# A hybrid decoder layer on eight cores: three places of a hand-written order of work are changed

## The chip, the cores and the metric

The kernel runs on the 8 cores of one Trainium2 chip. Each core computes its own part and writes to no other core. The metric is device microseconds of the slowest core, the median over several executions.

## What is computed

One layer of a hybrid decoder, in float32. The prompt has 2048 tokens, the decoding batch 8 sequences of 8 new tokens; the model width is 1024.

```python
z = rmsnorm(x, w_pre_mix) @ w_in          # columns split among the head groups
# group A (8 heads, dk=32, dv=64): gated linear recurrence
log_a = log_sigmoid(lr_g @ gla_gate_up + gla_gate_b) / 16
S_t = diag(a_t) S_{t-1} + k_t^T v_t;  o_t = q_t S_t      # exact, chunk by chunk
# group B (8 query heads, 2 kv heads, hd=64): window of 128 keys, ALiBi, learned sink
h = x + rmsnorm(concat(A, B) @ w_out, w_post_mix)
f = rmsnorm(h, w_pre_ffn)
h = h + rmsnorm((silu(f @ w_gate) * (f @ w_up)) @ w_down, w_post_ffn)
h = h + sigmoid(h @ w_ple_gate) * (p @ w_ple_proj)
```

The outputs are the new hidden states of prompt and decoding tokens, the recurrent states and the last 128 keys and values of both.

## The kernel before

Each core owns 256 tokens of the prompt (tiles 0 and 1, of 128) and one decoding sequence (the tile called SMP, of 8 tokens). Because the recurrence needs the state at the start of the core's own tokens, each core also walks through the 14 tiles of 128 tokens ahead of them (PRE = 14, the prefix tiles), which cost every core the same.

**The order is written out by hand.** The function schedule (below) fills the list ORDER with items such as ("unit", 12) or ("p1b", 5). Each engine's program walks through the whole list and does its own part of each item, or nothing. What is ahead of an item in the list is ahead of it on each engine that has a part in both; between engines only semaphores order the work.

**Weights** come in units of 8 blocks of 128x128 (512 KB, one DMA issued by SyncE into one of 6 slots). ScalarE rounds a unit into its large half (item wh, L1073, a copy of 128x1024), VectorE subtracts to get the small half (item wl, L1461, written over the raw weights), TensorE runs 24 matmuls, three for each block (item unit, L1971), and VectorE takes the result out of PSUM (item evict, L1479). The two halves of unit n+2 are made at unit n. A unit waits for its own small half (semaphore w_lo) and for nothing else of VectorE.

**The prefix tiles** run in the loop over j. For tile j: p1a, eight pairs of matmuls that give the tile's keys and the low-rank input of the decay gate (L2039); p1lr, ScalarE scales that input into lr_s (L1173); p1b, TensorE transposes it (L2044), ScalarE copies it to lr_t (L1178), VectorE subtracts to make the low part of lr_t (L1593); p1c, one matmul gives the gate (L2051), which waits for L1593; p1l and p1la, ScalarE and VectorE make its logarithm, split in two parts (L1182 to L1189, L1582 to L1589); p1d, TensorE sums it over tokens (L2057, L2062), ScalarE takes the exponential (L1189), VectorE makes the decayed keys kt (L1601). The statistics of two tiles (p1sq, p1rs, p1rv, L1168, L1162 to L1164, L1570 to L1578) are made together in the odd tiles. Tile j's p1c is TensorE's first item of step j+1, its p1d comes in step j+2 (j+1 for the sums of the tile before). Beside this run the steps of the window attention ("swa": scores L2131 and L1686, exponentials L1265, the normalising multiplications of GpSimd L1023, the transpositions L2189 and their copies L1273, the values L2213).

**What follows** is a loop over x. It starts with a last unit and the decoding tile's ten steps (one per x): GpSimd subtracts gate sums for each of three levels (diff, L949 and L950), ScalarE takes the exponential (lev, L1225), VectorE multiplies it into keys and queries (decay, L1655 and L1660), TensorE multiplies these (level, L2118). All of it waits until kt of the 14th tile is there. At x = 1 ScalarE and VectorE split six tiles of kt (ktx, L1413 and L1861). From x = 3 on TensorE multiplies the prefix keys with the inputs, 28 half tiles (p2, L2094 for those in plain float32, L2091 for the 12 in halves, whose inputs are split by ScalarE, L1420, and VectorE, L1867). Levels of all tiles share four buffers: GpSimd's diff waits until decay of the level four before it has been done. The output projection, the feed-forward layer and the last gate follow.

Of the kernel before, what the change touches and what calls it, by code (L numbers as in the profile page):

```python
# [38 lines left out]
PRE = (SEQ - PT) // P  # L39
# [156 lines left out]
LEAD = 2  # L196

XT_RING, XK_RING = 3, 4
EARLY_XK = XK_RING - 1
P2_AHEAD = 2  # L200
OWN_LR = LR_PAD + LOW_RANK
# [16 lines left out]
def add(*item):  # L218
    ORDER.append(item)


def slot(n, between=None, ahead=True, late=None, final=None, behind=False):

    if n + LEAD < NU and ahead and n + LEAD not in DIRECT:
        if behind:
            add("wh", n + LEAD)
        else:
            add("split", n + LEAD)
    if late is not None:
        add("late", late)  # L230
    if n + RING - 1 < NU:
        add("load", n + RING - 1)
    add("unit", n)
    if between:
        add(between, 0)
    if final:
        for m in finished(n):
            add("sq", final, m)
    add("evict", n)
    if behind:  # L240
        add("wl", n + LEAD)


# [28 lines left out]
def schedule():  # L272
# [12 lines left out]
    unit = 0  # L285
    for j in range(len(UNITS_AT)):
        n = j - Z_AFTER
        if j == 0:
            add("load", 2)
            add("p1load", 3)  # L290
            add("load", 3)
            add("p1load", 4)
            add("p1loadk", 2)
            add("load", 4)
            add("p1loadk", 3)
            add("load", 5)
            for i in range(3):
                add("p1a", i)
            for k in range(HB):
                add("sp", "X", k)  # L300
            add("split", 0)
            add("unit", 0)
            for k in range(HB, KM):
                add("sp", "X", k)
            add("split", 1)
            for k in range(KM):
                add("sq", "X", k)
                add("sum", "X", k)
            add("unit", 1)
            add("p1sq", 0)  # L310
            add("wh", 2)
            add("p1sq", 1)
            add("p1rs", 0)
            add("p1rv", 0)
            add("wl", 2)
            add("mean", "X", 0)
            add("mean", "X", 1)
            add("gprep")
            add("split", 3)
            add("p1lr", 0)  # L320
            add("p1b", 0)
            add("root", "X")
            add("gate", 0)
            add("evict", 0)
            add("evict", 1)
            add("p1sq", 2)
            unit = 2
            continue
        if j == 1:
            add("load", 6)  # L330
        if j > 1 and j + 3 < PRE:
            add("p1load", j + 3)
        if j + 3 < PRE:
            add("p1loadk", j + 3)
        if PRE - 3 <= j < PRE:
            add("p2load", j + 3 - PRE)
        if j < PRE:
            add("p1lr", j)
        if 0 <= j - 1 < PRE:
            add("p1c", j - 1)  # L340
        if 0 <= j - 2 < PRE:
            add("p1d", j - 2)
        if 0 <= j - 1 < PRE:
            add("p1l", j - 1)
        beside(3 * j)
        if 0 <= j - 1 < PRE:
            add("p1la", j - 1)
        for i in range(UNITS_AT[j]):
            if i:
                beside(3 * j + 1)  # L350
                add("p1b", j)
            slot(unit, behind=True)
            unit += 1
        if 1 <= n <= 4:
            add("gate", n)
        beside(3 * j + 1)
        if 2 <= j < PRE:
            add("p1b", j)
        if j + 2 < PRE:
            add("p1sq", j + 2)  # L360
        if j % 2 and j + 2 < PRE:
            add("p1rs", (j + 1) // 2)
        if j % 2 and j + 2 < PRE:
            add("p1rv", (j + 1) // 2)
        if 2 <= j and j + 1 < PRE:
            add("p1a", j + 1)
        beside(3 * j + 2)
# [7 lines left out]
    j = state_units = half_at = 0  # L375
# [161 lines left out]
def build(nc, A, O):  # L537
    ctx = ExitStack()
    with ctx:
# [400 lines left out]
        def _(gp):  # L940
# [22 lines left out]
            def ends(t):  # L963
                wait(gp, a_eg.sem, a_eg.at(t, 0))
                stop = tokens(t).stop
                TT(gend[:, :, :], z[:, ZG:ZG + 2, stop - 1:stop],
                   cols[:, C_GN:C_GN + 1].rearrange("p (a b) -> p a b", a=1).broadcast_to([P, 2, 1]), ALU.mult
                   ).then_inc(p_gend.sem, 1)
# [35 lines left out]
            def decoding_tile(s):  # L1004
                t = SMP
                if s == 0:
                    begin(t)
                    diff(t, 0)
                    diff(t, 1)
                    ends(t)  # L1010
                elif s == 1:
                    diff(t, 2)
                elif s == 3:
                    keys(t)
                    diagonal(t)
                elif s == 4:
                    queries(t)
# [40 lines left out]
        def _(act):  # L1058
# [253 lines left out]
            def decoding_tile(s):  # L1312
                t = SMP
                if s == 0:
                    for m in range(4):
                        act.wait_ge(*evicted(GROUPS[("zsq", m)]))
                    act.wait_ge(*evicted(GROUPS[("zsk", 0)]))
                    A_(sqd[:, :].rearrange("p (m i) -> p m i", m=4), zs(t, ZSQ, ZSQ + 4), ACT.Copy).then_inc(a_q.sem, 1)
                    act.wait_ge(kc_in, 32)
                    for g in range(2):  # L1320
                        A_(kdec[rows(g), g, P:P + DT], zsk[rows(g), tokens_x(t)], ACT.Copy).then_inc(a_q.sem, 1)
                    lev(t, 0)
                    lev(t, 1)
                elif s == 2:
                    diagonal(t)
                    ends(t)
                    lev(t, 2)
                elif s == 3:
                    values(t)
                    act.wait_ge(v_max.sem, v_max.at(t, 4))  # L1330
                    A_(scd[:], scd[:], ACT.Exp, bias=st_dec[:, 1:2], accum_out=st_dec[:, 3:4]).then_inc(a_exp.sem, 1)
                    A_(st_dec[:, 4:5], st_dec[:, 2:3], ACT.Exp).then_inc(a_exp.sem, 1)
                elif s == 5:
                    by_token(t)
                    act.wait_ge(v_den.sem, v_den.at(t, 2))
                    A_(scd[:], scd[:], ACT.Copy, scale=st_dec[:, 7:8]).then_inc(a_norm, 1)
                elif s == 7:
                    act.wait_ge(t_pt.sem, t_pt.at(t, 1))
                    n = 2 * 4 * DT
                    A_(ptd[:, 0, :], ps[:, 4, 0:n], ACT.Copy).then_inc(a_pt.sem, 1)  # L1340
                    A_(ptd[0:DT, 1, :], ps[0:DT, 4, P:P + n], ACT.Copy).then_inc(a_pt.sem, 1)
                elif s == 9:
                    act.wait_ge(t_os, 1)
                    A_(mix[:, 0:4, tokens(t)], ps[:, 0, 0:4 * DT].rearrange("p (j i) -> p j i", j=4), ACT.Copy
                       ).then_inc(a_os, 1)
                    out_window(t)
# [108 lines left out]
        def _(dve):  # L1455
# [341 lines left out]
            def decoding_tile(s):  # L1797
                t = SMP
                if s == 0:
                    masked_queries(t)  # L1800
                elif s == 1:
                    decay(t, 0)
                    decay(t, 1)
                elif s == 2:
                    dve.wait_ge(t_sc.sem, t_sc.at(t, 1))
                    V.tensor_tensor(scd[:], ps[0:2 * 4 * DT, 4, 0:P + DT], bias_dec[:], ALU.add).then_inc(v_sc.sem, 1)
                    dve.wait_ge(v_sc.sem, v_sc.at(t, 1))
                    V.reduce_max(st_dec[:, 0:1], scd[:], AX.X).then_inc(v_max.sem, 1)
                    dve.wait_ge(v_max.sem, v_max.at(t, 1))
                    V.tensor_tensor(st_dec[:, 5:6], st_dec[:, 0:1], sink_dec[:], ALU.max).then_inc(v_max.sem, 1)  # L1810
                    dve.wait_ge(v_max.sem, v_max.at(t, 2))
                    V.tensor_scalar(st_dec[:, 1:2], st_dec[:, 5:6], -1.0, None, ALU.mult).then_inc(v_max.sem, 1)
                    V.tensor_tensor(st_dec[:, 2:3], sink_dec[:], st_dec[:, 5:6], ALU.subtract).then_inc(v_max.sem, 1)
                elif s == 3:
                    decay(t, 2)
                elif s == 4:
                    denominators(t)
                elif s == 5:
                    for l in range(LD):
                        put_level(t, l)  # L1820
                elif s == 7:
                    update(t)
# [626 lines left out]
```

## Time and profile before

| what | us |
|---|---|
| median of the runs shown (496.37 to 497.83) | 497.1 |
| the profiled execution | 496.26 |
| its span, on the slowest core (core 2) | 494.5 |
| spans of cores 0, 1, 3, 4, 5, 6, 7 | 492.8, 494.4, 494.2, 491.2, 493.5, 493.1, 493.7 |

The span runs from the first to the last instruction of a core; 1.8 us of the execution's own time lie outside it. In the rows below PE is TensorE, DVE VectorE, ACT ScalarE, POOL GpSimd. A row of a timeline gives the start in us from the span's start, the duration, the engine, the line, the operation, output and inputs, the number of instructions merged, and in brackets how long the engine stood idle ahead of it and what ended the wait. Where x2 or more instructions are merged, the duration is that of all of them. Neighbouring instructions of one engine overlap a little.

### The profile page before, as it was taken

How to read it: one execution, taken by the hardware profiler on the slowest of the kernel's cores; microseconds unless marked ns; L12 is line 12 of the kernel's file. 1: busy time of each engine (PE TensorE's matmuls, PEld its weight loads, DVE VectorE, ACT ScalarE, POOL GpSimd, SP SyncE). 2: the span in 40 equal slices, each digit the busy share in tenths (PEclk: the TensorE clock that was granted, in tenths of full speed). 3: DMA queues.
4: the chain of work that ended last, by engine and by line, in shares of the span. 5: the costliest groups of instructions: out<-in, count | busy, mean ns of one | idle time of the engine just before them, and what ended most of it. 6: DMA issues, size and time to landing. Idle time of an engine off the chain costs nothing.

```text
span 494.5 us, 8890 instructions; the slowest of 8 cores (491.2 to 494.5 us)
## 1 busy us (share of the span) xinstructions
PE 473.0 (96%) x3454; PEld 436.5 (88%) x3454; DVE 328.2 (66%) x640; ACT 261.0 (53%) x521; POOL 39.1 (8%) x65
## 2 busy tenths in 40 slices
PE   6889999999979899999999999999999999999996
PEld 5679887878977788889997999999999999999896
DVE  2478668736757538678967897777777754343693
ACT  2496576654855453216766764455445444545462
POOL 0000000300204115400200000000000000101000
PEclk9999999999999989999999999999999999999999
DMA  8999775857313433324674455655555555566441
GB/s 206 331 295 317 223 244 162 233 152 212 106 47 90 128 103 98 117 87 151 151 221 129 141 168 185 177 178 182 186 185 179 182 186 179 179 182 181 151 131 44
DMA packets 29082, 84.02 MB, mean 170 GB/s; under 512 B 4144, under 2 KB 7120, under 8 KB 29040
## 3 DMA queue, kind: packets, MB, share of 16 engines
q1 hardware_dynamic: 29040, 83.45, 55.5%
q8 instruction: 27, 0.44, 0.4%
q14 instruction: 15, 0.12, 0.1%
HBM read 82.09 MB, written 1.47 MB: 169 GB/s over the span
## 4 chain that ended last, share of the span: by engine, by line
PE 74%; DVE 9%; ACT 9%; DMA 4%; issue 2%; SPq 2%; POOL 0%; DVEq 0%; ACTq 0%
PE ps L1971 48%; PE ps L2094 7%; PE ps L2039 4%; PE ps L1950 4%; DMA x<-in_x 3%; DVE wl L1461 2%; PE ps L2118 2%; ACT wh L1073 1%; ACT sc L1265 1%; PE ps L1933 1%; ACT xk_raw L1168 1%; PE ps L2091 1%; DMA xk<-in_x_tok 1%; PE ps L2131 1%; PE ps L2213 1%
## 5 line engine op out<-in xcount | busy, mean ns | idle before, releaser
L1971 PE MATMUL ps<-xh,wh 128*128 128x264 f32 (+1 forms) x576 | 165.7, 288 | 2.4 <-DVE wl L1461 2.4
L1971 PE MATMUL ps<-xl,wh 128*128 128x264 f32 (+1 forms) x576 | 164.3, 285 | 0.0
L1971 PE MATMUL ps<-xh,wl 128*128 128x264 f32 (+1 forms) x576 | 164.1, 285 | 0.0
L1461 DVE TENSOR_TENSOR wl<-w_raw,wh 128x1024 fp32r<-128x1024 f32 x100 | 123.2, 1233 | 60.2 <-ACT wh L1073 60.1
L1073 ACT ACTIVATE wh<-w_raw 128x1024 fp32r<-128x1024 f32 x100 | 105.5, 1056 | 86.1 <-PE ps L1971 73.5
L1971 PEld LDWEIGHTS ps<-xh,wh 128*128 128x128 f32 x576 | 108.5, 188 | 3.3 <-DVE wl L1461 3.1
L1971 PEld LDWEIGHTS ps<-xl,wh 128*128 128x128 f32 x576 | 108.5, 188 | 0.1
L1971 PEld LDWEIGHTS ps<-xh,wl 128*128 128x128 f32 x576 | 108.1, 188 | 0.0
L2039 PE MATMUL ps<-klw,xt_raw 128*128 128x272 f32 x224 | 54.1, 395 | 3.9 <-ACT klw L1399 2.7
L2039 PEld LDWEIGHTS ps<-klw,xt_raw 128*128 128x128 f32 x224 | 41.5, 191 | 13.3 <-ACT klw L1399 3.5
L1971 PE MATMUL ps<-gh,wh 128*128 128x264 f32 x176 | 50.1, 285 | 0.0
L1971 PE MATMUL ps<-gh,wl 128*128 128x264 f32 x176 | 50.0, 284 | 0.0
L1971 PE MATMUL ps<-gl,wh 128*128 128x264 f32 x176 | 49.9, 284 | 0.0
L2094 PE MATMUL ps<-kt,xk 128*128 128x256 f32 x176 | 42.1, 393 | 0.0
L2094 PEld LDWEIGHTS ps<-kt,xk 128*128 128x128 f32 x176 | 33.6, 196 | 5.1
L1971 PEld LDWEIGHTS ps<-gh,wl 128*128 128x128 f32 x176 | 33.2, 188 | 0.0
L1971 PEld LDWEIGHTS ps<-gl,wh 128*128 128x128 f32 x176 | 33.1, 188 | 0.0
L1971 PEld LDWEIGHTS ps<-gh,wh 128*128 128x128 f32 x176 | 33.1, 188 | 0.0
L1032 POOL TENSOR_TENSOR ssq<-ssq,sq 128x264 f32<-128x264 f32 x6 | 4.6, 759 | 214.7 <-ACT sq L1119 214.7
L1601 DVE SCALAR_TENSOR_TENSOR kt<-ps,tok_stat,soft 128x256 f32<-128x256 f32 x14 | 6.8, 483 | 20.0 <-ACT soft L1189 20.0
L1023 POOL TENSOR_TENSOR sc<-sc,st 128x1024 f32<-128x1024 f32 x4 | 7.6, 1922 | 128.7 <-DVE st L1709 128.7
L1950 PE MATMUL ps<-mix,w_raw 128*128 128x264 f32 x64 | 14.8, 389 | 1.2 <-ACT mix L1392 1.2
(263 smaller groups left out, 656.6 us busy)
## 6 DMA issues: line engine op xcount, KB each, us to landing
w_raw<-in_w SPq DMA_DIRECT2D x106, 512.0 KB, 4.7
xk_raw<-in_x_tok SPq DMA_DIRECT2D x14, 512.0 KB, 6.8
xk<-in_x_tok SPq DMA_DIRECT2D x28, 256.0 KB, 2.9
xt_raw<-in_x_ch SPq DMA_DIRECT2D x13, 512.0 KB, 5.1
x<-in_x SPq DMA_DIRECT2D x2, 784.0 KB, 12.8
kl_raw<-in_w_kl SPq DMA_DIRECT2D x4, 272.0 KB, 7.5
out_y<-x SPq DMA_DIRECT2D x8, 132.0 KB, 1.9
xt_raw<-in_x_ch SPq DMA_DIRECT2D x2, 256.0 KB, 6.4
```

What stands on the lines that cost most here:

```text
L1023: TT(probs, probs, lane(st[:, 8, :], HEADS).broadcast_to([P, HEADS, P]), ALU.mult).then_inc(p_norm.sem, 1)
L1073: A_(wh[i % LARGE][:], w_raw[n % RING], ACT.Copy).then_inc(w_hi, 1)
L1168: A_(xk_raw[s][:], xk_raw[s][:], ACT.Square, accum_out=ss[:, i:i + 1]).then_inc(a_ssq, 1)
L1265: A_(sc[:, :, m, g, :], sc[:, :, m, g, :], ACT.Exp, bias=st[:, 3, i:i + 1], accum_out=st[:, 5, i:i + 1]).then_inc(a_exp.sem, 1)
L1461: V.tensor_tensor(wl[s][:], w_raw[s], wh[(SPLIT_COUNT[n] - 1) % LARGE][:].bitcast(f32), ALU.subtract).then_inc(w_lo, 1)
L1601: V.scalar_tensor_tensor(kt[:, i, :], ps[:, p1_bank(i), 0:GK], rs2[:, i:i + 1], soft[s][:], ALU.mult, ALU.mult).then_inc(v_kt, 1)
L1933: mm = MM(ps[:, g.bank, q * GK:q * GK + GK], o[a][:, k, q * P:q * P + P], w[b][:, at * 2 * P:at * 2 * P + 2 * P], start=(first and x_ == 0 ...
L1950: mm = MM(ps[:, g.bank, 0:N], w_raw[n % RING][:, at * P:at * P + P], x[:, k, OWN] if u.kind == "ple" else mix[:, k, :], start=first, stop= ...
L1971: mm = MM(out, w[a][:, at * P:at * P + P], o[b], start=(first and x_ == 0), stop=(last and x_ == 2), skip_group_check=True)
L2039: mm = MM(ps[:, b, 0:KL], xt[:, k * P:k * P + P], klw[:, k, :], start=(k == 0), stop=(k == KM - 1))
L2094: mm = MM(out, xk2[j % XK_RING][:, c * P:c * P + P], kt[:, i, :], start=(i == 0 and c % 2 == 0), stop=(i == PRE - 1), skip_group_check=True)
L2118: last = MM(level_bank(r_, l, w)[:, q * 2 * rt_:(q + 1) * 2 * rt_].rearrange("p (h i) -> p h i", h=2), kd[i % 4][rows(r_), q, 0:w], qd[i % ...
```

## The change

Three edits of the order. First, in prefix tiles 2 to 13 the item wl (small half of the unit two ahead) no longer follows the eviction, but comes after the tile's gate items, window step and p1b. Second, in tile 13 the item p1b (transposition, copy and subtraction) comes ahead of the tile's unit and not behind it. Third, in the decoding tile level 2 is made in the same step as levels 0 and 1: on GpSimd in step 0 ahead of ends (before: step 1), on ScalarE in step 0 (before: step 2), on VectorE in step 1 (before: step 3). No instruction is added or left out.

```diff
+EARLY_B = (13,)
+LOW_LAST = range(2, PRE)
...
-def slot(n, between=None, ahead=True, late=None, final=None, behind=False):
+def slot(n, between=None, ahead=True, late=None, final=None, behind=False, low=True):
...
     add("evict", n)
-    if behind:
+    if behind and low:
         add("wl", n + LEAD)
...
         if 0 <= j - 1 < PRE:
             add("p1la", j - 1)
+        if j in EARLY_B:
+            add("p1b", j)
         for i in range(UNITS_AT[j]):
             if i:
                 beside(3 * j + 1)
                 add("p1b", j)
-            slot(unit, behind=True)
+            slot(unit, behind=True, low=(j not in LOW_LAST))
             unit += 1
         if 1 <= n <= 4:
             add("gate", n)
         beside(3 * j + 1)
-        if 2 <= j < PRE:
+        if 2 <= j < PRE and j not in EARLY_B:
             add("p1b", j)
+        if j in LOW_LAST:
+            add("wl", unit - 1 + LEAD)
...
# GpSimd, decoding tile
                     diff(t, 0)
                     diff(t, 1)
+                    diff(t, 2)
                     ends(t)
-                elif s == 1:
-                    diff(t, 2)
...
# ScalarE, decoding tile
                     lev(t, 0)
                     lev(t, 1)
+                    lev(t, 2)
                 elif s == 2:
                     diagonal(t)
                     ends(t)
-                    lev(t, 2)
...
# VectorE, decoding tile
                 elif s == 1:
-                    decay(t, 0)
-                    decay(t, 1)
+                    for l in range(LD):
+                        decay(t, l)
...
-                elif s == 3:
-                    decay(t, 2)
```

## Rows read from the trace of the kernel before

**Rows 1.** The page's part 1: busy time and share of the span, slowest core (2).

```profile
PE 473.0 (96%) x3454; PEld 436.5 (88%) x3454; DVE 328.2 (66%) x640; ACT 261.0 (53%) x521; POOL 39.1 (8%) x65
```

**Rows 2.** The waits of TensorE, core 2: us in total, times, longest.

```profile
PE ps L2051 <- DVE lr_t L1593: 3.3, 4, 1.6
```

**Rows 3.** Timeline of TensorE, 93 to 146 us: start, us, what, wait and releaser.

```profile
93.79 0.39 PE L2051 MATMUL ps<-gate_r,lr_t 96*128 96x256 f32 x1 [0.57 <-DVE lr_t L1593]
...
98.62 1.06 PE L2189 MATMUL ps<-ident,sc 128*128 128x128 f32 x8 [0.18 <-ACT sc L1273]
...
138.84 0.39 PE L2051 MATMUL ps<-gate_r,lr_t 96*128 96x256 f32 x1 [1.59 <-DVE lr_t L1593]
...
143.35 1.06 PE L2189 MATMUL ps<-ident,sc 128*128 128x128 f32 x8
...
144.25 0.27 PE L2044 MATMUL ps<-ident,lr_s 128*96 128x128 f32 x1
...
145.45 0.38 PE L2051 MATMUL ps<-gate_r,lr_t 96*128 96x256 f32 x1 [0.93 <-DVE lr_t L1593]
```

**Rows 4.** Timeline of VectorE around the waits of rows 3.

```profile
136.91 0.42 DVE L1479 SCALAR_TENSOR_TENSOR og<-ps,rs 128x264 f32<-128x264 f32 x1
...
137.25 1.21 DVE L1461 TENSOR_TENSOR wl<-w_raw,wh 128x1024 fp32r<-128x1024 f32 x1
...
138.49 0.29 DVE L1593 TENSOR_TENSOR lr_t<-ps,lr_t 32x128 fp32r<-32x128 f32 x1
```

**Rows 5.** Timeline of ScalarE around the same waits.

```profile
94.81 0.30 ACT L1173 ACTIVATE lr_s<-ps,tok_stat 128x48 f32<-128x48 f32 x1 [3.35 <-DVE tok_stat L1578]
...
133.94 0.25 ACT L1178 ACTIVATE lr_t<-ps 96x128 fp32r<-96x128 f32 x1
...
142.14 1.07 ACT L1273 ACTIVATE sc<-ps 128x512 f32<-128x512 f32 x2
```

**Rows 6.** Timeline of VectorE and of TensorE in prefix tile 10.

```profile
118.25 1.41 DVE L1686 SCALAR_TENSOR_TENSOR sc<-dist,ps 128x256 f32<-128x256 f32 x4
...
121.19 1.13 PE L2131 MATMUL ps<-zsk,z 64*128 64x256 f32 x8
```

**Rows 7.** Timeline of TensorE at the decoding tile's levels.

```profile
162.91 0.25 PE L2118 MATMUL ps<-qd,kd 64*8 64x8 f32 x8 [1.50 <-DVE qd L1660]
...
163.23 0.36 PE L2091 MATMUL ps<-kth,xk2h 128*128 128x256 f32 x1
```

**Rows 8.** Timeline of VectorE at the decoding tile.

```profile
158.33 2.38 DVE L1655 TENSOR_TENSOR kd<-z,e_lev 128x16 f32<-128x16 f32 x1
...
161.42 0.34 DVE L1810 TENSOR_TENSOR st_dec<-st_dec,sink_dec 64x1 f32<-64x1 f32 x1
...
161.94 0.68 DVE L1867 TENSOR_TENSOR xk2l<-xk,xk2h 128x512 fp32r<-128x512 f32 x1
...
162.62 0.23 DVE L1660 TENSOR_TENSOR qd<-qm,e_lev 128x8 f32<-128x8 f32 x2
```

**Rows 9.** Timeline of GpSimd and of ScalarE at the decoding tile.

```profile
154.89 0.20 POOL L950 TENSOR_TENSOR e_lev<-z 128x8 f32<-128x8 f32 x1
...
158.52 0.72 POOL L961 TENSOR_TENSOR qk<-z 128x256 f32<-128x256 f32 x1
...
161.30 0.46 POOL L950 TENSOR_TENSOR e_lev<-z 128x128 f32<-128x128 f32 x1
...
162.93 0.40 POOL L949 TENSOR_TENSOR e_lev<-z 128x128 f32<-128x128 f32 x1 [1.18 <-DVE qd L1660]
...
154.78 1.47 ACT L1413 ACTIVATE kth<-kt 128x1536 fp32r<-128x1536 f32 x1
```

**Rows 10.** Core 2: 24 matmuls; a window (last three: granted clock, DMA share, GB/s).

```profile
176.36 6.98 PE L2094 MATMUL ps<-kt,xk 128*128 128x256 f32 x24
...
176.00:178.00 2.00, 2.00 (x8) 1.64 (x7) 2.00 (x7) 1.99 (x8) 0.00 (x0) 0.52 0.02 6
```

**Rows 11.** Core 4: the same 24 matmuls.

```profile
174.73 5.45 PE L2094 MATMUL ps<-kt,xk 128*128 128x256 f32 x24
```

## The prediction

> **What bounds the kernel now.** The first view is the page's part of busy times: TensorE is busy for 473.0 of 494.5 us [rows 1], so a change of order can only pay where TensorE stands idle, some 21 us in all. So the second view is TensorE's list of waits. The gate's matmul p1c waits four times, 3.3 us in sum, for VectorE's part of p1b [rows 2]. The timeline gives the places: 0.57 us at 93.79 (tile 7), 1.59 us at 138.84 (tile 12) and 0.93 us at 145.45 (tile 13) [rows 3]; the fourth, the 0.2 us that are left, is tile 0's and is not touched. One more wait is 1.50 us, at 162.91, for the queries of the decoding tile's level 2 [rows 7]. These four, 4.59 us or 0.9% of the time, are what the three edits aim at, and the most they can bring. A measurement of this kernel can tell from no change about 2%, some 10 us.
>
> The other timelines are read for one question at each wait: what is late next, once this one is gone.
>
> **Edit 1, the small half behind p1b.** VectorE's order in tile 12 is eviction, small half, low part of lr_t; the last two start at 137.25 and 138.49 [rows 4], and ScalarE's copy, which the low part also needs, was done at 134.19 [rows 5]. The low part can therefore take the small half's place: it starts at 137.25, takes 0.29 us, and p1c follows 0.06 us behind its end as it does now (138.78 to 138.84), at 137.60. TensorE was ready at 138.84 - 1.59 = 137.25. Gain 1.24 us, and 0.35 us of wait is left, because VectorE is itself late there.
>
> In tile 7 the same exchange brings p1c up to its 0.57 us. But VectorE's next work, the five small statistics, stands behind both items in either order and ends no earlier. ScalarE's scaling waits for it until 94.81 [rows 5], and ScalarE's further chain is what TensorE's second group of transpositions already waits for, 0.18 us at 98.62 [rows 3]. So TensorE comes 0.57 us earlier to a time that stays, and stands there 0.75 us. I count 0.
>
> Where p1b waits for ScalarE's copy, the small half now waits with it, 1.24 us later than before. Its reader is the unit two tiles on (tiles 12 and 13 alone are 6.6 us apart, 138.84 to 145.45 [rows 3]), so no unit waits. What is queued behind it on VectorE is the danger. The tightest place is tile 10: the scores at 118.25 take 1.41 us and shift by 1.2 us to end at 120.9; TensorE's second round of scores needs them at 121.19 [rows 6]. 0.3 us are left, cost 0. If that cover were gone, the step would cost its overrun. Bounds of edit 1: -1.8 us (both waits pay) to 0 (the 1.24 us are lost at a later wait as those of tile 7 are).
>
> **Edit 2, tile 13's transposition first.** Now TensorE goes from the last window transpositions (143.35) to the transposition at 144.25, and the chain transposition, copy, subtraction leads to p1c at 145.45: 1.20 us [rows 3]. Afterwards the transposition (0.27 us, some 0.2 of TensorE's time as neighbours overlap; moved, not saved) stands ahead of the unit and both its followers lie beside it, and p1c comes straight behind the window transpositions. Gain 1.20 - 0.2 = 1.0 us. The copy moves ahead of ScalarE's large half and of the window copies of 142.14, which end at 143.21 [rows 5]; they come 0.16 us later relative to TensorE, and so does TensorE by its own transposition, so the 0.14 us between 143.21 and 143.35 remain. Bounds: -1.2 (the whole interval) to -0.7 us (that copy makes the second transpositions wait by 0.3 us).
>
> Tiles 12 and 13 are the last of the chain that ends in the last kt, and the whole decoding tile waits for it, so 1.24 + 1.0 = 2.24 us pass on to x = 0 with all engines alike.
>
> **Edit 3, three levels in one step.** The wait of 1.50 us is for decay of level 2, which starts behind VectorE's split of the first half tile (xk2l, 161.94) and ends at 162.85 [rows 8]. Level 2's products and two transpositions take TensorE from 162.91 to 163.23 [rows 7], and at 163.23 it needs that same xk2l. Moving decay(2) ahead of xk2l only swaps two pieces of VectorE's queue. Term by term:
> - ScalarE now waits for GpSimd's third pair of subtractions before it can split kt; that split started at 154.78, and the pair ends at 155.09, or 154.95 once GpSimd's one instruction of ends stands behind it [rows 9]. With ScalarE's small exponential of 0.13 us the split moves to some 155.12, and VectorE's part waits for it: +0.34 us.
> - decay(2) (three instructions, 162.54 to 162.85) now stands ahead of xk2l: xk2l would end at 162.62 + 0.34 + 0.31 = 163.27, and p2 start at 163.33, instead of 163.23: +0.10 us. So without more the gain of 1.5 us is gone.
> - What GpSimd does to VectorE is the third term. VectorE's product of 2x8 columns at 158.33 took 2.38 us, where two of 8 columns at 162.62 took 0.23: GpSimd ran its instructions on end in that time, the longest of 0.72 us at 158.52. The 64x1 operation at 161.42 took 0.34 us, to 161.76, which is when GpSimd's subtraction of 161.30 ended [rows 8, 9]. Now the third level's products will fall where those subtractions run (each pair 0.8 us), and as GpSimd's next pair waits for these products (it starts at 162.93 now, released by them [rows 9]), it follows at once, onto the 64x1 operation and xk2l. By rows: products done at 162.1 to 162.35, next pair until 163.2, xk2l from 163.4 to 164.1, p2 at 164.1 or 164.2. That is +0.7 to +0.95 against 163.23.
>
> I take +0.8 us for edit 3, nearest to the rows of the one place where the two engines met. Bounds: -1.5 us (VectorE escapes the block, TensorE goes on from 162.91 - 1.50 = 161.41 without a wait) to +2.3 us (one product blocked anew as long as at 158.33, 2.38 - 0.2, on top of 0.10).
>
> A rule of the skill bears on this term. The Trainium skill (SBUF — State Buffer, "Who interferes with whom") says that GpSimd and a VectorE instruction with two SBUF inputs take turns at one shared port pair, and whoever starts first keeps it for one whole instruction. The trace agrees that VectorE blocks, but its 2.38 us are longer than any one of GpSimd's instructions there (0.72 at most), so it lost several turns. By the rule each meeting would cost one subtraction of 0.4 us and edit 3 some +0.5; by the rows +0.8.
>
> **The sum.** -1.24 - 1.0 + 0.8 = -1.45 us. The profiled execution took 496.26 us (its span 494.5 and 1.8 around it) and would take 494.8; the median of the runs shown is 0.8 above that, so the prediction is 497.1 - 1.45 = 495.6 us. Behind 163.23 every transfer of the inputs is released by TensorE's own progress, so the shift stays until the end.
>
> **The rivals.**
> - All four waits pay. For it: each stands in the list with its releaser. Against it: the two next waits named above. -1.59 - 0.57 + 0.35 - 1.0 - 1.5 = -4.3: 492.8 us.
> - The clock's fall goes away. On core 2 the granted clock was 0.52 at 176 to 178 us, down to the lower of the two levels (1.2 and 2.4 GHz), right behind the short matmuls of the decoding tile; 24 matmuls took 6.98 us there, and 5.45 us on core 4, where no fall is [rows 10, 11]. Less waiting ahead of them may spare all cores, and all must be spared, as the slowest counts. -1.45 - 1.53 = -3.0: 494.1 us.
> - The other side: a second fall of the clock. Edit 3 breaks TensorE's wait of 1.5 us into two, of some 1.0 ahead of level 2 and 1.35 ahead of p2, 2.3 us together. If the clock falls there as well as at 176 us on the slowest core, the same 24 matmuls' price comes again, 1.53 us, and some 0.2 for the small work between them: -1.45 + 1.75 = +0.3: 497.4 us, slower than before. It decides from the point at which a granted clock below 1.00 stands between 160 and 174 us of the slowest core. The Trainium skill (TensorE: Matmul & The Clock Gate, "HAM oscillation — how this bites in real kernels") says that waits between bursts of matmuls bring such falls, by which this rival would be likelier than I make it; the fall in rows 10 came without a wait right ahead of it.
> - The gain of tiles 12 and 13 doesn't pass on: ScalarE, which has the logarithms of tile 13 to make, ends no earlier, as in tile 7. Against it: in tile 12 ScalarE's copy was done at 134.19, long ahead of TensorE [rows 5]; in tile 7 it was behind. Then -1.24 - 1.0 fall to some -0.5, with +0.8: 497.4 us.
>
> **How the numbers follow.** Forecast 0.54; all waits pay 0.10; the fall goes 0.13; second fall 0.12; not passed on 0.11. The forecast's own range is 494.9 (edit 3 costs 0.1) to 496.9 (edit 3 at its upper bound is rarer than that; it costs 2.1). The 8-in-10 range leaves out the lowest rival and a little above: 493.4 to 497.6. All cases lie within 2% of 497.1, that is between 487.2 and 507.0; for slips that no row shows I give 0.03 to faster and 0.02 to slower.
>
> **What would show it.** Right: the waits of p1c of tile 12 at about 0.35 us and of tile 13 gone; that of tile 7 gone, with some 0.75 us ahead of the transpositions behind it; the last kt some 2.2 us earlier; the wait for level 2 at about 1 us, and a new wait of over 1 us of p2's first half in halves for xk2l; GpSimd's subtractions running over the third level's products. Wrong: level 2's wait gone and none in its place (the step edit 3), kt no earlier (edits 1 and 2), or another count of clock falls on the slowest core.

## The result, and the profile after

The changed kernel takes 495.18 us (median), the kernel before 496.83 us beside it; the ratio is 0.9953, with a 95% interval of 0.9938 to 0.9968, so it is 2.3 us faster (1.6 to 3.1), a quarter of what would count as a difference on the scale of 2%. Some executions of every kernel are 2% and more slower, with a lower granted clock on some cores (here four of the changed kernel's twelve, 506 to 548 us, and one of the eleven of the kernel before, 527 us): the medians hold them, the ratios leave them out (without them the medians are 494.7 and 496.8 us), and where a kernel had too few others for a ratio it is read by the marks below on its undisturbed cores. 495.6 us with a gain of 1.45 us had been forecast: the sign holds, and the gain is 0.9 us larger; 1.45 lies just below the measured interval. The profiled execution has spans of 489.2 to 492.2 us (before: 491.2 to 494.5), the slowest core is core 5.

Spans of single cores scatter by 3 us, since the first 46 us differ between cores and the clock falls on some of them. So all kernels below are read by marks: the time of an event less the time at which TensorE's matmuls of prefix tile 3 end their wait for the kt of tile 0 (the expectations below name this zero point after tile 2, in whose step it stands). No edit touches it: up to tile 5 every p1c stands within 0.01 us of the same place against it in all kernels. This is the mark in both kernels (timeline of TensorE, core 2 before and core 5 after):

```profile
47.40 3.90 PE L2039 MATMUL ps<-klw,xt_raw 128*128 128x272 f32 x16 [0.48 <-DVE kt L1601]
```

```profile
47.12 3.91 PE L2042 MATMUL ps<-klw,xt_raw 128*128 128x272 f32 x16 [0.49 <-DVE kt L1606]
```

Medians over the cores, in us behind that mark. "Last kt" is the start of GpSimd's first instruction of the decoding tile, which waits for that kt. "First half tile in halves" is the start of its first matmul. The end is that of the earliest core, which had no fall of the clock at the decoding tile; it is worked out from spans given to 0.1 us:

| kernel | p1c tile 12 | p1c tile 13 | last kt | first half tile in halves | end |
|---|---|---|---|---|---|
| before | 91.42 | 98.04 | 105.36 | 115.81 | 445.06 |
| changed | 90.23 | 95.72 | 103.04 | 113.47 | 442.62 |
| edit 1 alone | 90.23 | 96.60 | 103.93 | 114.36 | 443.62 |
| edit 2 alone | 91.42 | 96.91 | 104.23 | 114.67 | 444.00 |
| edit 3 alone | 91.43 | 98.03 | 105.36 | 115.78 | 444.72 |
| GpSimd held | 90.24 | 95.74 | 103.06 | 111.84 | 440.74 |
| edit 1 in tile 12 only | 90.29 | 95.78 | 103.09 | 113.52 | 442.44 |
| normalising late | 89.73 | 95.34 | 102.65 | 113.07 | 442.11 |
| low half behind statistics | 89.06 | 94.56 | 101.87 | 112.29 | 441.56 |
| all three additions | 88.75 | 94.34 | 101.66 | 110.45 | 439.59 |
| ends ahead of levels | 90.22 | 95.72 | 103.04 | 113.53 | 442.81 |
| GpSimd held, without edit 3 | 90.23 | 95.72 | 103.03 | 111.82 | 441.09 |

Marks of one kernel agree within some 0.1 us between cores, except the end, which differs by 0.3 to 1.0 us between cores without a fall.

The gain is complete at the last kt: 105.36 - 103.04 = 2.32 us, 2.34 at the first half tile in halves, 2.4 at the end. The timeline of TensorE in the changed kernel (core 5), where rows 3 show the kernel before:

```profile
92.34 0.49 PE L2054 MATMUL ps<-gate_r,lr_t 96*128 96x256 f32 x1
...
98.31 1.06 PE L2192 MATMUL ps<-ident,sc 128*128 128x128 f32 x8 [1.23 <-ACT sc L1278]
...
137.39 0.39 PE L2054 MATMUL ps<-gate_r,lr_t 96*128 96x256 f32 x1 [0.47 <-DVE lr_t L1598]
...
138.96 0.27 PE L2047 MATMUL ps<-ident,lr_s 128*96 128x128 f32 x1
...
142.07 1.06 PE L2192 MATMUL ps<-ident,sc 128*128 128x128 f32 x8
142.89 0.36 PE L2054 MATMUL ps<-gate_r,lr_t 96*128 96x256 f32 x1
```

The waits for lr_t are gone in tiles 7 (92.34) and 13 (142.89), and 0.47 us is left in tile 12 [rows 3]. In return the second window transpositions of tile 8 wait 1.23 us at 98.31, where it was 0.18. The transposition of tile 13 stands at 138.96, ahead of the unit.

One more place gains that no list of waits shows. In tile 6 of the kernel before (core 2), p1c starts 0.06 us behind the end of lr_t's low part, as in tile 12, but no idle time is put down ahead of it. VectorE, then TensorE:

```profile
85.32 0.29 DVE L1593 TENSOR_TENSOR lr_t<-ps,lr_t 32x128 fp32r<-32x128 f32 x1
```

```profile
85.67 0.39 PE L2051 MATMUL ps<-gate_r,lr_t 96*128 96x256 f32 x1
```

In the changed kernel (core 5) the low part is done 0.8 us before p1c, which starts at 85.05, that is 37.93 instead of 38.27 us behind the mark:

```profile
83.93 0.29 DVE L1598 TENSOR_TENSOR lr_t<-ps,lr_t 32x128 fp32r<-32x128 f32 x1
```

```profile
85.05 0.48 PE L2054 MATMUL ps<-gate_r,lr_t 96*128 96x256 f32 x1
```

What was hidden in tile 7, seen in VectorE's timeline of the changed kernel (core 5):

```profile
88.29 1.30 DVE L1592 CAST la_h<-la 128x256 fp32r<-128x256 f32 x1
89.62 2.00 DVE L1594 TENSOR_TENSOR la_l<-la,la_h 128x256 fp32r<-128x256 f32 x1
...
92.31 1.23 DVE L1466 TENSOR_TENSOR wl<-w_raw,wh 128x1024 fp32r<-128x1024 f32 x1
93.46 0.16 DVE L1575 TENSOR_SCALAR tok_stat<-tok_stat 128x2 f32<-128x2 f32 x1
```

The statistics still start behind the small half, at 93.46, and ScalarE waits 3.54 us for them, until 94.50. The cast and the subtraction ahead take 1.30 and 2.00 us; a tile on they take 0.29 and 0.42.

The decoding tile, first VectorE, then GpSimd, then TensorE (core 5; compare rows 7 to 9):

```profile
156.07 2.37 DVE L1660 TENSOR_TENSOR kd<-z,e_lev 128x16 f32<-128x16 f32 x1
158.37 0.23 DVE L1665 TENSOR_TENSOR qd<-qm,e_lev 128x8 f32<-128x8 f32 x2
158.52 0.16 DVE L1660 TENSOR_TENSOR kd<-z,e_lev 128x16 f32<-128x16 f32 x1
158.60 0.23 DVE L1665 TENSOR_TENSOR qd<-qm,e_lev 128x8 f32<-128x8 f32 x2
...
159.40 0.15 DVE L1815 TENSOR_TENSOR st_dec<-st_dec,sink_dec 64x1 f32<-64x1 f32 x1
...
159.81 0.67 DVE L1870 TENSOR_TENSOR xk2l<-xk,xk2h 128x512 fp32r<-128x512 f32 x1
```

```profile
158.37 0.20 POOL L972 TENSOR_TENSOR gend<-z,cols 128x2 f32<-128x2 f32 x1
158.67 0.43 POOL L955 TENSOR_TENSOR e_lev<-z 128x128 f32<-128x128 f32 x1
159.07 0.45 POOL L956 TENSOR_TENSOR e_lev<-z 128x128 f32<-128x128 f32 x1
159.48 0.39 POOL L955 TENSOR_TENSOR e_lev<-z 128x128 f32<-128x128 f32 x1
159.84 0.94 POOL L956 TENSOR_TENSOR e_lev<-z 128x128 f32<-128x128 f32 x1
```

```profile
158.47 0.67 PE L2121 MATMUL ps<-qd,kd 64*8 64x8 f32 x24
159.07 0.38 PE L2170 MATMUL ps<-ident,ke 128*8 128x128 f32 x2
160.63 0.36 PE L2094 MATMUL ps<-kth,xk2h 128*128 128x256 f32 x1 [1.18 <-DVE xk2l L1870]
```

The wait for level 2 is gone: all 24 level matmuls run on end at 158.47. The same idle time stands 2 us later, 1.18 us ahead of the first half tile in halves, released by VectorE's split. GpSimd's four subtractions run over the small operations and the split, as forecast, but of the third level's products they meet the end alone: these start at 158.52, behind GpSimd's two-column instruction, and the first subtraction comes at 158.67. VectorE is hardly held up: products 0.16 and 0.23, the 64x1 operation 0.15 us, less than before (0.34 [rows 8]). At 159.84 it is GpSimd that waits (0.94 us).

The clock fell on four cores behind the decoding tile (1, 4, 5, 7), and before on five (0, 1, 2, 3, 5). On core 5 after (windows; granted clock third from the end):

```profile
172.00:174.00 2.00, 2.00 (x26) 1.84 (x22) 0.98 (x1) 1.98 (x2) 0.00 (x0) 1.00 0.39 131
174.00:176.00 2.00, 2.00 (x8) 1.64 (x8) 2.00 (x8) 1.99 (x8) 0.00 (x0) 0.69 0.00 0
176.00:178.00 2.00, 2.00 (x6) 1.55 (x6) 0.49 (x3) 0.08 (x1) 0.91 (x1) 0.50 0.03 8
```

Cores with the fall end at 444.3 to 445.1 us behind the mark, those without at 442.6 to 443.2; the medians are 1.8 us apart. No second fall is there. It can come: in the kernel with edit 2 alone, core 5 had a granted clock of 0.57 from 164 to 168 us and fell again at 178, and ended 0.8 us behind the three cores with one fall.

### The profile page after: what moved, and what is told of

It reads as the page before. It is cut to its first block, busy times and chain, and to the rows that moved or that the text cites. A ratio compares the mean times of both kernels' runs of the same rounds, so it can differ in the third digit from the quotient of the medians.

```text
span 492.2 us, 8890 instructions; the slowest of 8 cores (489.2 to 492.2 us)
## 1 busy us (share of the span) xinstructions
PE 474.6 (96%) x3454; PEld 438.3 (89%) x3454; DVE 328.2 (67%) x640; ACT 261.8 (53%) x521; POOL 39.3 (8%) x65
## 4 chain that ended last, share of the span: by engine, by line
PE 72%; DVE 10%; ACT 8%; DMA 4%; SPq 3%; issue 2%; POOL 0%; DVEq 0%; ACTq 0%
PE ps L1974 48%; PE ps L2097 7%; PE ps L2042 5%; DMA w_raw<-in_w 3%; DVE wl L1466 2%; PE ps L2121 2%; PE ps L1953 1%; ACT sc L1270 1%; ACT wh L1078 1%; PE ps L1936 1%; SPq L917 1%; DMA xk<-in_x_tok 1%; PE ps L2094 1%; PE ps L2134 1%; ACT xk_raw L1173 1%
## 5 line engine op out<-in xcount | busy, mean ns | idle before, releaser
L2042 PE MATMUL ps<-klw,xt_raw 128*128 128x272 f32 x224 | 57.2, 411 | 4.4 <-ACT klw L1404 2.1
L2042 PEld LDWEIGHTS ps<-klw,xt_raw 128*128 128x128 f32 x224 | 43.6, 200 | 14.7 <-ACT klw L1404 3.6
```

Of the source, the lines that this page charges most:

```text
L2042: mm = MM(ps[:, b, 0:KL], xt[:, k * P:k * P + P], klw[:, k, :], start=(k == 0), stop=(k == KM - 1))
```

## The experiments

**Each edit alone.** The three edits were taken one by one. In the changed kernel an empty EARLY_B leaves edit 2 out and an empty LOW_LAST edit 1, so these lines leave edit 3 alone:

```diff
-EARLY_B = (13,)
-LOW_LAST = range(2, PRE)
+EARLY_B = ()
+LOW_LAST = ()
```

The kernels with edit 1 alone and edit 2 alone have one of the two lists empty, and the decoding tile's steps as before.

Edit 1 alone:

> Edit 1 alone (the small halves of tiles 2 to 13 behind p1b). Theory: it pays in tile 12 only, the gate's matmul of tile 12 comes 1.2 us earlier, measured from the first TensorE wait for kt in tile 2, and the end with it: 1.2 us faster than the kernel before. The matmul of tile 7 comes about 1 us earlier and all of it is lost at the second window transpositions of tile 8. Rival: the gain of tile 7 passes on too; then tile 12's matmul comes 2.2 us earlier.

Measured: tile 12's p1c 91.42 to 90.23, 1.19 us earlier, the last kt 1.43, the end 1.44 us. Theory held for tile 12 and for tile 7, whose p1c comes 1.19 us earlier and that of tile 8 only 0.10. The 0.24 us that come on top in tile 13 are a part of that tile's own wait, 0.93 us before (core 4):

```profile
142.98 0.38 PE L2057 MATMUL ps<-gate_r,lr_t 96*128 96x256 f32 x1 [0.69 <-DVE lr_t L1599]
```

Edit 2 alone:

> Edit 2 alone (tile 13's transposition ahead of its unit). Theory: the edits add up, the gate's matmul of tile 13 and the last kt come 1.1 us earlier, the end too. Rival: edit 2 pays only together with edit 1 (VectorE, still with the small half behind the eviction, is late for the low part of lr_t); then under 0.5 us.

Measured: p1c of tile 13 and the last kt 1.13 us earlier, the end 1.1 us; ratio to the kernel before 0.996 (0.994 to 0.998). It pays by itself. 1.43 + 1.13 = 2.56 is 0.24 more than both bring together (2.32): the 0.24 us of tile 13's wait that both would take.

Edit 3 alone:

> Edit 3 alone (the decoding tile's three levels in one step). Theory: it only swaps the place of TensorE's wait, from level 2 to the first half tile in halves, and is worth 0.0 us within 0.1. Rival, the prediction's step: GpSimd's subtractions block VectorE there, and it costs 0.8 us. Second rival: alone it pays 0.5 us or more, and the other edits take that away.

Measured: the first half tile in halves at 115.78 against 115.81. Edit 3 is worth 0.03 us. Both rivals fall, the prediction's 0.8 us among them. The times gave 0.9974 (0.9954 to 0.9993), 0.3 to 2.3 us faster; the marks have none of it, and where it comes from stays open.

**Where edit 1 pays.** Only tile 12 keeps the new order.

```diff
-LOW_LAST = range(2, PRE)
+LOW_LAST = (12,)
```

> The changed kernel with edit 1 in tile 12 alone (in tiles 2 to 11 and 13 the small half is back behind the eviction). Theory: those tiles bring nothing, since what they win is lost one tile on; all marks from tile 12's gate matmul on stand where they stand in the changed kernel, within 0.1 us, the last kt 103.0 us behind the mark of tile 2. Rival: the exchange in tile 7 or 13 has a share of the 2.3 us; then the last kt comes later by that share, 0.2 to 1.2 us.

Measured: the last kt at 103.09 against 103.04. With edit 2 there, eleven of the twelve exchanges of edit 1 bring nothing. Tile 12's p1c stands at 90.29, 1.13 us earlier than before: that is the exchange of tile 12 by itself.

**What holds tile 7.** The small half of tile 7 goes behind the statistics as well.

```diff
-        if j in LOW_LAST:
+        if j in LOW_LAST and j != 7:
             add("wl", unit - 1 + LEAD)
...
             add("p1rv", (j + 1) // 2)
+        if j == 7:
+            add("wl", unit - 1 + LEAD)
```

> The changed kernel, with the small half of tile 7 behind the statistics too, not only behind p1b. Theory: the statistics are what holds ScalarE's chain there (scaling, exponential, large half, window copies), they come 1.2 us earlier and TensorE's 1.2 us wait for the second transpositions of tile 8 falls below 0.2: 1.0 us faster than the changed kernel. Rival: ScalarE's chain is held by something else in that tile; then nothing moves.

Measured: the marks 1.16 to 1.18 us earlier than in the changed kernel (last kt 101.87), the end 1.1, time 0.9939 of the kernel before (0.9909 to 0.9970). VectorE's and TensorE's timelines of that kernel (core 2):

```profile
91.96 0.29 DVE L1600 TENSOR_TENSOR lr_t<-ps,lr_t 32x128 fp32r<-32x128 f32 x1
92.28 0.17 DVE L1577 TENSOR_SCALAR tok_stat<-tok_stat 128x2 f32<-128x2 f32 x1
...
93.16 1.22 DVE L1468 TENSOR_TENSOR wl<-w_raw,wh 128x1024 fp32r<-128x1024 f32 x1
```

```profile
97.14 1.06 PE L2194 MATMUL ps<-ident,sc 128*128 128x128 f32 x8
```

The statistics start at 92.28 and not behind the small half, and the second transpositions at 97.14 have no wait. So it is shown what absorbed the gain of tile 7: the statistics, queued behind the small half.

**GpSimd's normalising multiplications.** They wait for VectorE's split of the logarithms.

```diff
                 gp.wait_ge(v_den.sem, v_den.at(t, 2))
+                gp.wait_ge(v_lal, (SWA_AT + SWA_EVERY * t + SWA_STEPS[5]) // 3)
```

> The changed kernel, with GpSimd's two normalising multiplications of 1.9 us each (window attention, tiles 7 and 12) held until VectorE has split the logarithms beside which they run now. Theory: the cast and the subtraction, 1.3 and 2.0 us long there, fall to 0.3 and 0.4, so VectorE is 2.5 us less late in tiles 7 and 12, TensorE's 1.2 us wait for the second transpositions of tile 8 and what is left of the wait in tile 12 (0.4 us) go: 1.0 to 1.6 us faster than the changed kernel. Rival: GpSimd then blocks the small half that follows (1.2 us alone) by as much as it blocked the cast, and TensorE waits for the normalised rows: no gain or a loss of up to 1 us.

Measured: the last kt 0.39 us earlier than in the changed kernel, time 0.9921 of the kernel before (0.9895 to 0.9947). VectorE's timeline of that kernel (core 1):

```profile
88.74 0.29 DVE L1593 CAST la_h<-la 128x256 fp32r<-128x256 f32 x1
89.07 0.43 DVE L1595 TENSOR_TENSOR la_l<-la,la_h 128x256 fp32r<-128x256 f32 x1
...
90.22 2.40 DVE L1467 TENSOR_TENSOR wl<-w_raw,wh 128x1024 fp32r<-128x1024 f32 x1
92.55 1.86 DVE L1576 TENSOR_SCALAR tok_stat<-tok_stat 128x2 f32<-128x2 f32 x1
```

The cast and the subtraction are short, and the block has moved: 1.2 us onto the small half and 1.7 onto a two-column operation. The statistics behind it come 0.3 us later than in the changed kernel, TensorE's wait in tile 8 grows from 1.23 to 1.53 us, and p1c of tile 8 is 0.3 us later. In tile 12, where no statistics are due, the rest of the wait goes: from p1c of tile 11 to that of tile 12 it is 7.28 us instead of 8.09. So 0.8 us are won there, 0.3 lost in tile 8 and 0.1 in tile 13. Theory and rival each hold in one tile.

**GpSimd's work for tile 0.** It is held until VectorE has done the decoding tile's nine products.

```diff
                 wait(gp, t_sv.sem, t_sv.at(t, 0))
+                if t == 0:
+                    gp.wait_ge(v_lev.sem, v_lev.at(SMP, 3 * LD))
```

> The changed kernel, with GpSimd's work for tile 0 (six multiplications and subtractions of 128 partitions) held until VectorE has done the decoding tile's products. Theory: VectorE's product that takes 2.4 us is blocked by that work; it falls to 0.2 us, the split of the first half tile comes some 2.2 us earlier, and TensorE's 1.2 us wait for it goes: 1.2 us faster than the changed kernel. Rival: the 2.4 us have another cause (the exponentials or the split of kt); then the product stays at 2.4 us and the time is that of the changed kernel.

Measured: the first half tile in halves at 111.84, 1.63 us earlier than in the changed kernel, and the end 1.6 us, by the medians of the cores without a fall. TensorE waits for neither level 2 nor the split any more. The product in VectorE's timeline (core 4):

```profile
156.50 0.16 DVE L1662 TENSOR_TENSOR kd<-z,e_lev 128x16 f32<-128x16 f32 x1
```

It fell from 2.37 to 0.16 us. So GpSimd's run for tile 0, whose results ScalarE first reads 18 us after it has begun, was what TensorE waited for, through VectorE. The next run shows the same for the order of before.

**Edit 3 under that hold.**

> Edits 1 and 2 with GpSimd held ahead of tile 0, and without edit 3 (level 2 in its later steps). Theory: edit 3 only swaps two pieces of VectorE's queue, so without it TensorE's first half tile in halves starts where it starts with it, 111.8 us behind the mark of tile 2, within 0.3 us. Rival: once GpSimd's block is gone, edit 3 has the worth that it was made for; then it starts 0.5 us or more later here than in the kernel with edit 3 and the hold.

Measured: 111.82 without edit 3, 111.84 with it. Where VectorE isn't late, edit 3 is worth nothing either; but here TensorE waits for neither level 2 nor the split, with or without it, so this run had no wait to win. That the swap of the two pieces brings nothing where there is one is shown by edit 3 alone.

**Why VectorE got its turn there and not here.** In tiles 0 and 1 GpSimd's two-column multiplication goes ahead of the first subtractions.

```diff
                     begin(t)
+                    ends(t)
                     diff(t, 0)
                     diff(t, 1)
-                    ends(t)
```

> The changed kernel, with GpSimd's two-column multiplication of tiles 0 and 1 (ends) ahead of their first four subtractions, not behind them. VectorE's blocked product (2.37 us) starts just as that short one runs. Theory: VectorE gets its turn only at such a short instruction, or where GpSimd pauses; then the product is done once the short one is reached, four subtractions of 0.36 us earlier, and takes some 0.9 us. Rival: it is the number of turns lost or the chance of the moment, not the short one; then the product stays at 2.2 us or more, up to where GpSimd pauses for level 2.

Measured (core 1), VectorE and GpSimd:

```profile
157.12 0.95 DVE L1660 TENSOR_TENSOR kd<-z,e_lev 128x16 f32<-128x16 f32 x1
157.99 1.72 DVE L1665 TENSOR_TENSOR qd<-qm,e_lev 128x8 f32<-128x8 f32 x2
```

```profile
158.00 0.18 POOL L972 TENSOR_TENSOR gend<-z,cols 128x2 f32<-128x2 f32 x1
```

The product takes 0.95 us as the theory said and ends as the short instruction runs, and the two products behind it are then blocked for 1.72 us, until GpSimd pauses at 159.61 for 0.18 us. The start of the first half tile in halves stays (113.53). The theory isn't whole: at 159.40 and 159.81 of the changed kernel VectorE got in between two full subtractions. What decides that is open.

**All three additions together.**

> The changed kernel with all three: GpSimd held ahead of tile 0 (1.6 us by its marks alone), the small half of tile 7 behind the statistics, the normalising multiplications held. Theory: the last two aim at the same 1.2 us wait and bring 1.0 to 1.6 us together; in sum 2.6 to 3.2 us faster than the changed kernel. Rival: the gains at tile 7 are lost at the next wait of the same tile's chain, and only the 1.6 us of GpSimd's hold remain.

Measured: 491.76 us, 0.9866 of the kernel before (0.9845 to 0.9886) where the changed kernel has 0.9953; by the marks 3.0 us earlier than it at the first half tile in halves and at the end. Against the kernel before the marks give 5.5 us at the end, just under the 5.7 to 7.7 us of the ratio. It is the fastest of the study. The last two additions bring 1.38 us together and not 1.17 + 0.39, since in tile 7 GpSimd's held multiplication now meets the statistics (core 0), which puts p1c of tile 8 at 54.98 where it is 54.48 without that hold:

```profile
91.21 1.90 DVE L1580 TENSOR_SCALAR tok_stat<-tok_stat 128x2 f32<-128x2 f32 x1 [1.33 <-ACT tok_stat L1174]
```

## Why the prediction was right, and where not

- **Edit 1, -1.24 us for tile 12: right.** 1.19 us measured, 1.13 by the exchange of tile 12 itself, with 0.47 us of wait left (0.35 forecast). By itself the edit brings another 0.24 in tile 13, which edit 2 takes where both are made.
- **Edit 1, tile 7 counted at 0: right**, by the cause named. Its size was off: TensorE came there 1.17 us earlier (92.34 - 47.12 = 45.22 behind the mark, 93.79 - 47.40 = 46.39 before) and not 0.57, and stands 1.23 us, not 0.75. Some 0.3 us of that were won a tile ahead, in tile 6, a place that the prediction's list of waits lacks. The rest is more than the bracket of 0.57 too: a bracket counts from the modelled end of the last matmul, while the next could have started earlier. So the 4.59 us of the four waits were not the most that could be won, though here both surpluses were lost again in tile 8.
- **Edit 1, tile 10 as the tightest place, cost 0: right**; nothing is lost there.
- **Edit 2, -1.0 us: right**, 1.13 alone, and 103.93 - 103.04 = 0.89 on top of edit 1, since 0.24 are shared.
- **Edit 3, +0.8 us: this is the step that failed**, in its third term, "what GpSimd does to VectorE". Its first two terms stood. Measured from the decoding tile's first GpSimd instruction (152.78 before, 150.21 after), ScalarE's split of kt starts at 2.31 us instead of 2.00 (+0.31; +0.34 forecast), and the swap of two pieces of one queue ate the 1.5 us, as said. The third term had the third level's products wait for one pair of GpSimd's subtractions and the split for the next pair: products done at 9.3 to 9.6 us, the split at 11.3, TensorE's start at 11.3 to 11.4. Measured were 8.62 and 10.27 us (9.84 before), and TensorE starts at 10.42 instead of 10.45. So edit 3 cost -0.03 us and not +0.8. All but the end of the products came ahead of the subtractions, and the split went in between two of them. Both kernels meet one long block of VectorE, 2.4 us at level 1; the term added further ones, and these did not come. The lines measured from, before (core 2) and after (core 5):

```profile
152.78 0.22 POOL L961 TENSOR_TENSOR qk<-z 128x16 f32<-128x16 f32 x1 [16.08 <-DVE kt L1601]
```

```profile
150.21 0.22 POOL L967 TENSOR_TENSOR qk<-z 128x16 f32<-128x16 f32 x1 [13.82 <-DVE kt L1606]
...
152.52 1.47 ACT L1418 ACTIVATE kth<-kt 128x1536 fp32r<-128x1536 f32 x1
```

- **The sizes together.** The forecast terms give -1.44 us (-1.45 in its text), measured were 2.3. The 0.8 us of the failed term are nearly all of the difference. That 495.6 and 495.18 us lie only 0.4 apart is in part luck: the kernel before took 0.3 us less beside it than in the runs that were forecast from, and by the median of 494.7 the distance is 0.9. The bounds 494.9 and 496.9 come out of the terms as 495.0 and 497.0.
- **The signs.** The waits of tiles 12 and 13 and the last kt (2.3 us earlier) came as described, and the new wait of over 1 us for xk2l too (1.18). The wait of about 1 us for level 2 didn't: it is gone.
- **The rule of the Trainium skill was nearer.** The Trainium skill (SBUF — State Buffer, "Who interferes with whom") says that whoever issues first has the shared ports for its whole instruction and the other is blocked meanwhile. At 159.84 the trace agrees: GpSimd waits for one split, 0.94 against 0.39 us. At 156.07 one instruction isn't enough: VectorE's 2.37 us span several of GpSimd's. By the rule +0.5 had been worked out, still too much.
- **The rivals.** All waits pay: two of the four did. The fall of the clock neither went away nor came twice. The gain passed on.

## What to carry to other kernels

A wait's releaser is only the first thing that is late: look in the same queue for the next piece that the same engine owes, and if both are needed within a few hundred ns, as level 2 and the split here (162.91 and 163.23 us), their exchange is worth nothing. A list of waits can miss one: tile 6's was seen only by setting the end of one engine's instruction beside the start of the other's. Work that runs far ahead of its need on one engine can block another one; here two waits on GpSimd and one more exchange on VectorE were worth more than the change itself. Read small differences by marks from a point that the change can't touch, not by spans.

## What was not expected of the hardware

- A VectorE product of 128x16 that takes 0.16 us took 2.37 us beside GpSimd's multiplications and subtractions, over six of them on end, and 0.95 us where GpSimd's instruction of two columns came ahead of the subtractions.
- A tensor_scalar of 128x2 with one input in SBUF took 1.86 us beside a GpSimd multiplication of 128x1024, against 0.16, and 1.90 us in the last kernel. The small half beside it took 2.40 against 1.22.
